# The first stage of a trunk kernel in four quarters of its modulation, and modulated rows in quarters

## The chip, the cores and the metric

The kernel runs on one core of one Trainium2 chip. The metric is the time of one execution on the device in microseconds, as the median of several executions; smaller is better. Beside it stands one execution taken with the hardware profiler.

## The reference

The program computes two layers of a trunk with x of 256 rows and 1024 features (SEQ 256, D 1024) and one vector c of 1024. Every layer has three sub-layers: an FFN, a mixer of three kinds of token mixing, and another FFN. Each sub-layer s is modulated by c and closed by a residual with a layer norm:

```python
sc = silu(c)
mod = (sc @ w_ada[l] + b_ada[l]).reshape(B, 3, 3, D)      # shift, scale, gate of three sub-layers
h = x * (1.0 + scale) + shift                             # modulated rows
gate, up = split(h @ w_up, 2);  y = (silu(gate) * up) @ w_down   # the FFN, hidden width 2816
x = layer_norm(alpha * x + 0.5 * (1.0 + g) * y)           # 1.0 in place of 0.5 for the mixer
```

w_ada[l] is 1024 x 9216, w_up[l, f] is 1024 x 5632, and everything is float32. Before the first FFN can start, the shift and the scale of the first sub-layer are needed: 1024 x 2048 of w_ada[0], multiplied by the vector sc.

## The kernel before

Six stages (two layers of FFN, mixer, FFN) run one after the other. All large products are made on PE from float32 operands that are split in two parts, a high one (`whi`, `hhi`: an ACT copy into the rounded type) and a low one (`wlo`, `hlo`: a DVE subtraction of the high part). Three matmuls (high by high, high by low, low by high) replace one: that is `mm3`.

**Weights.** SP streams all weights in units of 1 MB through a ring of five slots, `wraw`. A unit has two halves of 1024 elements in each partition; a half is split by `split` on ACT and then on DVE. PE counts used halves in `w_used`, and SP waits for that count before it fills a slot again (`free`). In an FFN, the up projection has 11 chunks of 256 gate and 256 up columns. A chunk is two units (four halves q, each two k-tiles of the contraction) and 48 matmuls of 512 columns: two tiles t of 128 rows, eight k-tiles, three matmuls each. The banks of `pg` alternate, so chunk c+2 writes the banks of chunk c. Behind a chunk come `silu` on ACT, `act_mul` on DVE, four transposes on PE (`act_transposes`), and a split of the result (`act_hi`, `act_lo`).

**The order of the work** is written out by hand: each engine has one instruction stream that runs in order, and semaphores tie the streams together. DVE and ACT take the splits, products and accumulations in the order in which the loops list them.

**The opening.** SP loads c and three small tables into `lnw`, then `pro`: the 1024 x 2048 part of w_ada in eight loads of 1 MB with 4 KB pieces, four for the shift and four for the scale, with x behind the second. DVE accumulates the rows of a load into `acc`, with `sc` as the scalar for each partition (L1485, 16 instructions), and after each half of them it transposes and reduces (`column_parts`, L1469 and L1471). PE folds the result (`mod_columns`, L890), DVE makes `modab` (`mod_cols`, L1494, L1495), ACT modulates the transposed x in halves of 512 features for each of two tiles (`modulate`: four instructions at L514, and L518 for the high part), and DVE forms the low part (`h_low`, L1510). Then PE starts its first chunk, half by half for tile 0 and then for tile 1. DVE and ACT make the first three splits (L1522, L532) ahead of that.

**The other stages.** The sums for the later stages' modulation go on beside the FFN and the mixer: POOL loads 512 KB of w_ada at a time into `aw` (L424), DVE accumulates it (`ada`, L1546), one or two to a chunk. At the end of a stage, `norm_stage` on DVE does the residual, the moments and the norm for tile 0 and tile 1; PE transposes the new x (`x_transposes`, L906), and ACT and DVE modulate it by halves as above. PE waits for `h_lo` before each quarter of the contraction, where two quarters share one count.

## Time and profile before

| | |
|---|---|
| median of 3 runs | 1368.32 us (1366.41 to 1368.32) |
| the profiled execution | 1371.43 us, span 1369.7 us |
| granted clock of TensorE, mean | 0.989 |
| PE busy | 1288.1 us, 94% of the span |
| DVE busy | 999.1 us, 73% |
| ACT busy | 659.9 us, 48% |
| DMA moved | 295.22 MB, mean 216 GB/s |

The profile comes from one execution. Busy shares are means over the span and mix stages with different limits; the windows and the chain of waits tell them apart. An instruction's line number is that of the program before, and where a helper issues many operations the tile's name tells them apart: `pg<-whi,hhi` at L927 is a matmul of the up projection, `wlo<-wraw,whi` at L1522 a weight split on DVE.

### The profile page before, as it was taken

How to read it: one execution, taken by the hardware profiler on the slowest of the kernel's cores; microseconds unless marked ns; L12 is line 12 of the kernel's file. 1: busy time of each engine (PE TensorE's matmuls, PEld its weight loads, DVE VectorE, ACT ScalarE, POOL GpSimd, SP SyncE). 2: the span in 40 equal slices, each digit the busy share in tenths (PEclk: the TensorE clock that was granted, in tenths of full speed). 3: DMA queues.
4: the chain of work that ended last, by engine and by line, in shares of the span. 5: the costliest groups of instructions: out<-in, count | busy, mean ns of one | idle time of the engine just before them, and what ended most of it. 6: DMA issues, size and time to landing. Idle time of an engine off the chain costs nothing.

```text
span 1369.7 us, 18373 instructions
## 1 busy us (share of the span) xinstructions
PE 1288.1 (94%) x7252; PEld 1069.0 (78%) x7252; DVE 999.1 (73%) x1252; ACT 659.9 (48%) x974; POOL 124.9 (9%) x218
## 2 busy tenths in 40 slices
PE   1699999899999998999999999989999999899996
PEld 1488887798888777888878888779888877788885
DVE  7677876597776687788667888559777759776545
ACT  0544444566743445445344444356675354544431
POOL 5000001000000011000100000100000001100000
PEclk9999999999999999999999999999999999999999
DMA  9588883766565347888649888467755543795550
GB/s 352 177 279 277 282 284 109 255 220 205 164 201 172 138 143 248 277 280 279 247 143 305 277 277 290 154 197 237 229 164 190 184 153 103 253 286 186 190 186 31
DMA packets 194085, 295.22 MB, mean 216 GB/s; under 512 B 14248, under 2 KB 158160, under 8 KB 194000
## 3 DMA queue, kind: packets, MB, share of 16 engines
q1 hardware_dynamic: 173488, 220.57, 48.3%
q0 software_dynamic: 20512, 73.48, 17.8%
q8 instruction: 57, 0.93, 0.3%
q14 instruction: 28, 0.23, 0.0%
HBM read 292.97 MB, written 1.05 MB: 215 GB/s over the span
## 4 chain that ended last, share of the span: by engine, by line
PE 79%; DVE 10%; ACT 4%; issue 3%; DMA 2%; POOL 1%; SPq 0%; POOLq 0%; ACTq 0%; DVEq 0%
PE pg L927 69%; DVE wlo L1522 2%; PE pt L952 1%; DMA wraw<-in_w_in_dram 1%; ACT lnw L514 1%; DVE acc L1485 1%; ACT whi L532 1%; DMA pro<-in_w_ada_dram 1%; PE pt L1254 1%; PE pt L1241 1%; PE pt L1093 1%; PE pt L1256 1%; DVE gates L1955 1%; DVE x L1630 1%; DVE part_sum L1471 1%
## 5 line engine op out<-in xcount | busy, mean ns | idle before, releaser
L1522 DVE TENSOR_TENSOR wlo<-wraw,whi 128x1024 fp32r<-128x1024 f32 (+1 forms) x408 | 479.7, 1200 | 174.7 <-ACT whi L532 174.4
L532 ACT ACTIVATE whi<-wraw 128x1024 fp32r<-128x1024 f32 (+1 forms) x408 | 405.6, 1035 | 203.6 <-PE pg L927 108.0
L927 PE MATMUL pg<-whi,hhi 128*128 128x512 f32 x1024 | 413.3, 404 | 17.8 <-DVE hlo L1510 12.1
L927 PE MATMUL pg<-whi,hlo 128*128 128x512 f32 x1024 | 402.8, 393 | 0.0
L927 PE MATMUL pg<-wlo,hhi 128*128 128x512 f32 x1024 | 402.6, 393 | 0.0
L927 PEld LDWEIGHTS pg<-whi,hhi 128*128 128x128 f32 x1024 | 194.7, 190 | 63.8 <-DVE hlo L1510 14.3
L927 PEld LDWEIGHTS pg<-whi,hlo 128*128 128x128 f32 x1024 | 194.2, 190 | 42.0
L927 PEld LDWEIGHTS pg<-wlo,hhi 128*128 128x128 f32 x1024 | 194.7, 190 | 38.1 <-issue 0.5
L1546 DVE SCALAR_TENSOR_TENSOR acc<-aw,sc,acc 128x1024 f32<-128x1024 f32 x128 | 163.5, 1278 | 0.0
L424 POOL DMA_DIRECT2D aw<-in_w_ada_dram x128 | 67.9, 531 | 775.3 <-DVE acc L1546 763.7
L927 PE MATMUL pg<-whi,athi 128*128 128x512 f32 x352 | 138.4, 393 | 0.0
L927 PE MATMUL pg<-whi,atlo 128*128 128x512 f32 x352 | 137.1, 389 | 0.0
L927 PE MATMUL pg<-wlo,athi 128*128 128x512 f32 x352 | 137.0, 389 | 0.0
L538 ACT ACTIVATE sg<-pg 128x256 f32<-128x256 f32 x88 | 33.7, 384 | 148.0 <-PE pg L927 148.0
L927 PE MATMUL pg<-hhi,whi 128*128 128x256 f32 (+1 forms) x336 | 96.8, 288 | 1.6 <-DVE wlo L1522 1.4
L927 PE MATMUL pg<-hhi,wlo 128*128 128x256 f32 (+1 forms) x336 | 95.6, 285 | 0.0
L927 PE MATMUL pg<-hlo,whi 128*128 128x256 f32 (+1 forms) x336 | 95.6, 284 | 0.0
L544 ACT ACTIVATE athi<-pt 128x512 fp32r<-128x512 f32 x44 | 26.3, 599 | 116.8 <-PE pt L952 116.8
L927 PEld LDWEIGHTS pg<-whi,atlo 128*128 128x128 f32 x352 | 66.1, 188 | 14.0
L927 PEld LDWEIGHTS pg<-wlo,athi 128*128 128x128 f32 x352 | 66.1, 188 | 13.7 <-issue 0.2
L927 PEld LDWEIGHTS pg<-whi,athi 128*128 128x128 f32 x352 | 66.1, 188 | 13.6 <-issue 0.2
L1535 DVE TENSOR_TENSOR act_t<-sg,pg 128x256 f32<-128x256 f32 x88 | 36.5, 419 | 52.6 <-ACT sg L538 52.4
(325 smaller groups left out, 1311.6 us busy)
## 6 DMA issues: line engine op xcount, KB each, us to landing
wraw<-in_ffn_w_up_dram SPq DMA_DIRECT2D x176, 512.0 KB, 5.6
aw<-in_w_ada_dram POOLq DMA_DIRECT2D x128, 512.0 KB, 4.6
wraw<-in_w_in_dram SPq DMA_DIRECT2D x104, 512.0 KB, 5.0
wraw<-in_ffn_w_down_dram SPq DMA_DIRECT2D x88, 512.0 KB, 4.6
pro<-in_w_ada_dram SPq DMA_DIRECT2D x8, 1024.0 KB, 14.1
wraw<-in_w_branch_dram SPq DMA_DIRECT2D x16, 512.0 KB, 4.2
wraw<-in_w_o_dram SPq DMA_DIRECT2D x16, 512.0 KB, 3.8
lnw<-in_ln_g_dram POOLq DMA_DIRECT2D x5, 512.0 KB, 4.1
```

Source lines behind the costliest of these rows:

```text
L424: pool.dma_start(aw[:, (g % 2) * D:(g % 2 + 1) * D], w_ada[la, k * P:(k + 1) * P, (3 * sa + c) * D:(3 * sa + c + 1) * D]).then_inc(S[f"ada ...
L514: ins = act.activation(lnw[:, t, c * P:(c + 1) * P], pt[:, 2 * t + half, (c % 4) * P:(c % 4 + 1) * P], ACT.Identity, bias=modab[:, 1, c:c ...
L532: act.activation(hi_view(n)[:, 0:size], wraw[:, q, o:o + size], ACT.Copy).then_inc(S["w_hi"], 1)
L538: act.activation(sg[:, t, :], pg[:, 2 * (c % 2) + t, 0:CW], ACT.Silu).then_inc(S["up_silu"], 1)
L544: act.activation(athi[:, 2 * c:2 * c + 2, :], src, ACT.Copy).then_inc(S["act_hi"], 1)
L927: ins = pe.matmul(out_ap, a[i], b[j], start=first and n == 0, stop=last and n == 2, skip_group_check=group)
L952: ins = pe.transpose(pt[:, c % 2, k * SEQ + t * P:k * SEQ + (t + 1) * P], act_t[:, t, k * P:(k + 1) * P], ident[:, :])
L1093: ins = pe.matmul(pt[:, 3, n:n + 1], sqr[:, c * SEQ + t * P:c * SEQ + (t + 1) * P], ones[:, 0:1], start=True, stop=True)
L1241: ins = pe.matmul(pt[r, t, c], gd(t, "ats")[r, c], gd(t, "x")[r, c], start=True, stop=True)
L1522: dve.tensor_tensor(lo, a, hi_view(n)[:, 0:size].bitcast(F32), ALU.subtract).then_inc(S["w_lo"], 1)
L1535: dve.tensor_tensor(act_t[:, t, :], sg[:, t, :], pg[:, 2 * (c % 2) + t, CW:2 * CW], ALU.mult).then_inc(S["act"], 1)
L1546: dve.scalar_tensor_tensor(out=a, in0=aw[:, (g % 2) * D:(g % 2 + 1) * D], scalar=sc[:, k:k + 1], in1=a, op0=ALU.mult, op1=ALU.add).then_in ...
```

## The change

The first stage is rebuilt, and modulated rows are handed over in quarters in all stages.

- w_ada for the first stage is loaded as four quarters of the features. A quarter holds 256 shift and 256 scale columns over the whole contraction, in two groups of two loads with 1 KB pieces. `acc` is not cleared: the first k-tile is written by a multiplication. The bias is added where `modab` is made.
- The columns are made by four matmuls of 128x1 with `ones` (`first_columns`), in place of DVE's transposes and reductions and PE's fold.
- The first two up chunks (`EARLY`) are taken together: behind each quarter of w_ada SP loads the quarter of the contraction of both, 1 MB with 2 KB pieces. PE runs 24 matmuls a quarter, in all four banks of `pg`, and puts the next quarter's columns before the last three of these. The later chunks run as before. The last steps of chunk 0 (its transposes, for one) come inside chunk 2.
- In chunks 4 and 5 DVE takes two accumulations for later stages in place of one at the end of the chunk, since chunk 1's places are gone.
- POOL no longer waits for DVE's memset of `acc`, and it builds masks in `aw` in place of `lnw`. The small tables are loaded to `gatebc`, those of the norms and the convolution behind x.
- `modulate` and `h_low` work on 256 features at a time: two scaled copies, one high part, one low part. PE's waits count quarters.

```diff
+    QUARTERS = 4
+    EARLY = 2
+    QW = D // QUARTERS
+    PRO_IN = [0, 1, 2, 2, 3, 3, 4, 5]
...
+        bias_c = sb("bias_c", [P, 2 * KD])
...
+            sp.dma_start(gatebc[0:8, 384:512], c_in.rearrange("b (k p) -> (b k) p", p=P)).then_inc(S["rows_in"], 16)
+            sp.dma_start(gatebc[0:16, 512:640], b_ada[0:1, 0:2 * D].rearrange("a (k p) -> (a k) p", p=P)).then_inc(S["rows_in"], 16)
+            def ada_quarter(q):
+                for g in (0, 1):
+                    d = pro[:, 2 * q + g, :].rearrange("p (k n c) -> p k n c", k=4, n=2)
+                    for n in (0, 1):
+                        w = w_ada[0, g * 4 * P:(g + 1) * 4 * P, n * D + q * QW:n * D + (q + 1) * QW]
+                        sp.dma_start(d[:, :, n, :], w.rearrange("(k p) c -> p k c", p=P)).then_inc(S[f"pro_in{PRO_IN[2 * q + g]}"], 16)
+            def early_unit(q):
+                d = wraw[:, q, :].rearrange("p (k n c) -> p k n c", k=2, n=2)
+                for n in (0, 1):
+                    w = w_up[0, 0, q * QW:(q + 1) * QW, n * HID:n * HID + EARLY * CW]
+                    sp.dma_start(d[:, :, n, :], w.rearrange("(k p) c -> p k c", p=P)).then_inc(S[f"raw_in{q}"], 16)
+            for q in range(QUARTERS):
+                ada_quarter(q)
+                if q == 0:
                     sp.dma_start(x[:, :, :], x_in[0].rearrange("(t p) d -> p t d", p=P)).then_inc(S["x_in"], 16)
+                    sp.dma_start(gatebc[0:48, 0:128], ln_g.rearrange("l s (k p) -> (l s k) p", p=P)).then_inc(S["x_in"], 16)
+                    sp.dma_start(gatebc[0:48, 128:256], ln_b.rearrange("l s (k p) -> (l s k) p", p=P)).then_inc(S["x_in"], 16)
+                    sp.dma_start(gatebc[0:96, 256:384], conv_w.rearrange("l t (c p) -> (l t c) p", p=P)).then_inc(S["x_in"], 16)
+                early_unit(q)
...
-                    for j in range(NCH):
+                    for j in range(EARLY if (l, f) == (0, 0) else 0, NCH):
...
-            pool.wait_ge(S["acc_zero"], 1)
-            pool.dma_start(acc[0:1, :], b_ada[0:1, 0:3 * D]).then_inc(S["first_row"], 16)
...
+            pool.memset(acc[:, 2 * D:3 * D], 0.0).then_inc(S["clr"], 1)
...
-            pool.wait_ge(S["pro_in2"], 32)
+            pool.wait_ge(S["masks_done"], 1)
+            pool.wait_ge(S["pro_in5"], 32)
             for g in range(2):
                 ada_load(g)
-            pool.wait_ge(S["col_tr"], 2)
+            pool.wait_ge(S["mod_mm"], QUARTERS)
...
+            def modulate_first(q, t):
+                act.wait_ge(S["mod_cols"], q + 1)
+                act.wait_ge(S["ln_xt"], 2 * t + q // 2 + 1)
+                for c in (2 * q, 2 * q + 1):
+                    ins = act.activation(lnw[:, t, c * P:(c + 1) * P], pt[:, 2 * t + c // 4, (c % 4) * P:(c % 4 + 1) * P],
                                          ACT.Identity, bias=modab[:, 1, c:c + 1], scale=modab[:, 0, c:c + 1])
                 ins.then_inc(S["h_f32"], 1)
-                act.wait_ge(S["h_f32"], at("h_f32", n))
-                act.activation(hhi[:, 4 * half:4 * half + 4, t * P:(t + 1) * P],
-                               lnw[:, t, half * 512:(half + 1) * 512].rearrange("p (k s) -> p k s", k=4),
+                act.wait_ge(S["h_f32"], 2 * q + t + 1)
+                act.activation(hhi[:, 2 * q:2 * q + 2, t * P:(t + 1) * P],
+                               lnw[:, t, q * QW:(q + 1) * QW].rearrange("p (k s) -> p k s", k=2),
                                ACT.Copy).then_inc(S["h_hi"], 1)
...
+            def modulate(at, k, t, half):
+                act.wait_ge(S["mod_cols"], at("mod_cols", k + 1))
+                act.wait_ge(S["ln_xt"], at("ln_xt", 2 * (NT * k + t) + half + 1))
+                for quarter in (2 * half, 2 * half + 1):
+                    n = 4 * (NT * k + t) + quarter + 1
+                    for c in (2 * quarter, 2 * quarter + 1):
+                        ins = act.activation(lnw[:, t, c * P:(c + 1) * P], pt[:, 2 * t + half, (c % 4) * P:(c % 4 + 1) * P],
+                                             ACT.Identity, bias=modab[:, 1, c:c + 1], scale=modab[:, 0, c:c + 1])
+                    ins.then_inc(S["h_f32"], 1)
+                    act.wait_ge(S["h_f32"], at("h_f32", n))
+                    act.activation(hhi[:, 2 * quarter:2 * quarter + 2, t * P:(t + 1) * P],
+                                   lnw[:, t, quarter * 256:(quarter + 1) * 256].rearrange("p (k s) -> p k s", k=2),
+                                   ACT.Copy).then_inc(S["h_hi"], 1)
...
-                        for h in range(3):
+                        for q in range(QUARTERS):
+                            modulate_first(q, 0)
+                            split(2 * q)
+                            modulate_first(q, 1)
+                            split(2 * q + 1)
+                        for h in range(4 * EARLY, 4 * EARLY + 3):
                             split(h)
-                        for t in range(NT):
-                            for half in (0, 1):
-                                modulate(counter(None), 0, t, half)
-                    for h in range(3 if first else 4, 7):
-                        split(h0 + h)
-                    for c in range(1, NCH):
+                        for c in range(EARLY - 1):
+                            silu(f, u0, 0, c)
+                            silu(f, u0, 1, c)
+                            act_hi(f, c)
+                    else:
+                        for h in range(4, 7):
+                            split(h0 + h)
+                    for c in range(EARLY if first else 1, NCH):
...
+            pe.transpose(pg[:, 0, 0:KD], gatebc[0:8, 384:512], ident[0:8, 0:8]).then_inc(S["w_used"], 4)
+            pe.transpose(pg[:, 1, 0:2 * KD], gatebc[0:16, 512:640], ident[0:16, 0:16]).then_inc(S["cols_T"], 1)
+            def first_columns(q):
+                d = pg[:, 0, 256:260] if q == 0 else pt[:, 0, 0:4]
+                pe.wait_ge(S["pro"], KD * (q + 1))
+                for part in (0, 1):
+                    for c in (2 * q, 2 * q + 1):
+                        ins = pe.matmul(d[:, 2 * part + c % 2:2 * part + c % 2 + 1],
+                                        acc[:, part * D + c * P:part * D + (c + 1) * P], ones[:, 0:1], start=True, stop=True)
+                ins.then_inc(S["mod_mm"], 1)
...
+            pe.wait_ge(S["fills"], 3)
+            first_columns(0)
+            pe.wait_ge(S["x_in"], 64)
             for t in range(NT):
                 x_transposes(t)
-            pe.wait_ge(S["masks_done"], 1)
-            pe.wait_ge(S["fold"], 1)
-            pe.wait_ge(S["col_red"], 2)
-            mod_columns(pg[:, 0, :])
...
+                def early_chunks():
+                    for h in range(2 * QUARTERS):
+                        q, k = h // 2, h % 2
+                        hi, lo = [w.rearrange("p (n c) -> p n c", n=2) for w in (hi_view(h)[:, :], wlo[:, q, k * 1024:(k + 1) * 1024])]
+                        pe.wait_ge(S["w_lo"], h + 1)
+                        for c in range(EARLY):
+                            w = [v[:, :, c * CW:(c + 1) * CW] for v in (hi, lo)]
+                            for t in range(NT):
+                                if c == 0 and k == 0:
+                                    pe.wait_ge(S["h_lo"], 2 * q + t + 1)
+                                if (c, t, h) == (1, 1, 0):
+                                    pe.wait_ge(S["cols"], 2)
+                                if (c, t, k) == (1, 1, 1) and q + 1 < QUARTERS:
+                                    first_columns(q + 1)
+                                ins = mm3(pg[:, 2 * c + t, :].rearrange("p (n c) -> p n c", n=2), h_part(h, t), w,
+                                          h == 0, h == 2 * QUARTERS - 1)
+                                if h == 2 * QUARTERS - 1:
+                                    if t == 0:
+                                        ins.then_inc(S["up_mm"], 1)
+                                    elif c == 0:
+                                        ins.then_inc(S["early_mm"], 1)
+                        ins.then_inc(S["w_used"], 1)
+                    pe.wait_ge(S["masks_done"], 1)
...
+                            pe.wait_ge(S["h_lo"], at("h_lo", 4 * (NT * (s - 1) + t) + q + 1))
...
+                    first = 3 * l + s == 0
+                    if first:
+                        early_chunks()
+                    else:
+                        first_chunk(h0, s)
+                    for c in range(EARLY if first else 1, NCH):
...
+                            if first and (c, q) == (EARLY, 0):
+                                act_transposes(0)
...
-            dve.memset(acc[:, :], 0.0).then_inc(S["acc_zero"], 1)
...
+            def fold_quarter(q):
+                a = acc[:, 0:2 * D].rearrange("p (n c) -> p n c", n=2)[:, :, q * QW:(q + 1) * QW]
+                for k in range(KD):
+                    n = PRO_IN[2 * q + k // 4]
+                    dve.wait_ge(S[f"pro_in{n}"], 32 * PRO_IN.count(n))
+                    w = pro[:, 2 * q + k // 4, k % 4 * 512:(k % 4 + 1) * 512].rearrange("p (n c) -> p n c", n=2)
+                    if k == 0:
+                        dve.tensor_scalar(a, w, sc[:, 0:1], None, ALU.mult).then_inc(S["pro"], 1)
+                    else:
+                        dve.wait_ge(S["pro"], KD * q + k)
+                        dve.scalar_tensor_tensor(out=a, in0=w, scalar=sc[:, k:k + 1], in1=a,
+                                                 op0=ALU.mult, op1=ALU.add).then_inc(S["pro"], 1)
+            def first_cols(q):
+                src = pg[:, 0, 256:260] if q == 0 else pt[:, 0, 0:4]
+                c = slice(2 * q, 2 * q + 2)
+                dve.wait_ge(S["mod_mm"], q + 1)
+                dve.scalar_tensor_tensor(out=modab[:, 0, c], in0=src[:, 2:4], scalar=1.0, in1=bias_c[:, KD + 2 * q:KD + 2 * q + 2],
+                                         op0=ALU.add, op1=ALU.add).then_inc(S["mod_a"], 1)
+                dve.wait_ge(S["mod_a"], q + 1)
+                dve.tensor_tensor(modab[:, 1, c], src[:, 0:2], bias_c[:, 2 * q:2 * q + 2], ALU.add).then_inc(S["mod_cols"], 1)
+            def h_low_first(q, t):
+                dve.wait_ge(S["h_hi"], 2 * q + t + 1)
+                c = slice(2 * q, 2 * q + 2)
+                dve.tensor_tensor(hlo[:, c, t * P:(t + 1) * P],
+                                  lnw[:, t, q * QW:(q + 1) * QW].rearrange("p (k s) -> p k s", k=2),
+                                  hhi[:, c, t * P:(t + 1) * P].bitcast(F32), ALU.subtract).then_inc(S["h_lo"], 1)
...
-            for u in range(PRO):
-                dve.wait_ge(S[f"pro_in{PRO_IN[u]}"], 16 * PRO_IN.count(PRO_IN[u]))
-                a = acc[:, u // 4 * D:(u // 4 + 1) * D]
-                for k in (0, 1):
-                    row = 2 * (u % 4) + k
-                    if row:
-                        dve.wait_ge(S["pro"], 2 * u + k)
-                    dve.scalar_tensor_tensor(out=a, in0=pro[:, u, k * D:(k + 1) * D], scalar=sc[:, row:row + 1], in1=a,
-                                             op0=ALU.mult, op1=ALU.add).then_inc(S["pro"], 1)
-                if u % 4 == 3:
-                    column_parts(0, u // 4)
...
             def h_low(at, k, t, half):
-                c = slice(4 * half, 4 * half + 4)
-                dve.wait_ge(S["h_hi"], at("h_hi", 2 * (NT * k + t) + half + 1))
-                dve.tensor_tensor(hlo[:, c, t * P:(t + 1) * P],
-                                  lnw[:, t, half * 512:(half + 1) * 512].rearrange("p (k s) -> p k s", k=4),
-                                  hhi[:, c, t * P:(t + 1) * P].bitcast(F32), ALU.subtract).then_inc(S["h_lo"], 1)
+                for quarter in (2 * half, 2 * half + 1):
+                    c = slice(2 * quarter, 2 * quarter + 2)
+                    dve.wait_ge(S["h_hi"], at("h_hi", 4 * (NT * k + t) + quarter + 1))
+                    dve.tensor_tensor(hlo[:, c, t * P:(t + 1) * P],
+                                      lnw[:, t, quarter * 256:(quarter + 1) * 256].rearrange("p (k s) -> p k s", k=2),
+                                      hhi[:, c, t * P:(t + 1) * P].bitcast(F32), ALU.subtract).then_inc(S["h_lo"], 1)
...
-                        for h in range(3):
+                        for q in range(QUARTERS):
+                            fold_quarter(q)
+                            first_cols(q)
+                            if q == 0:
+                                dve.wait_ge(S["cols_T"], 2)
+                                dve.tensor_copy(cols[:, :], pg[:, 3, 0:192]).then_inc(S["cols"], 1)
+                            h_low_first(q, 0)
+                            split(2 * q)
+                            h_low_first(q, 1)
+                            split(2 * q + 1)
+                        for h in range(4 * EARLY, 4 * EARLY + 3):
                             split(h)
-                        mod_cols(True, counter(None), 0, 0)
-                        for t in range(NT):
-                            for half in (0, 1):
-                                h_low(counter(None), 0, t, half)
-                    for h in range(3 if first else 4, 7):
-                        split(h0 + h)
-                    for c in range(1, NCH):
+                        dve.tensor_reduce(fold[:, :], ident[:, :].rearrange("p (q i) -> p i q", q=4), AX.X,
+                                          ALU.add).then_inc(S["cols"], 1)
+                        dve.wait_ge(S["first_row"], 16)
+                        for c in range(EARLY - 1):
+                            act_mul(f, 0, c)
+                            act_mul(f, 1, c)
+                            act_lo(f, c)
+                    else:
+                        for h in range(4, 7):
+                            split(h0 + h)
+                    for c in range(EARLY if first else 1, NCH):
...
-                        if g < done:
-                            ada(g)
-                            g += 1
+                        for n in range(2 if first and c in (4, 5) else 1):
+                            if g < done:
+                                ada(g)
+                                g += 1
```

## Rows read from the trace of the kernel before

**Rows 1.** The page: busy us (share of span) and instructions of each engine.
```profile
PE 1288.1 (94%) x7252; PEld 1069.0 (78%) x7252; DVE 999.1 (73%) x1252; ACT 659.9 (48%) x974; POOL 124.9 (9%) x218
```

**Rows 2.** Windows: length, busy PE, PEld, DVE, ACT, POOL; clock, DMA share, GB/s.
```profile
20.00:30.00 10.00, 0.00 (x0) 0.00 (x0) 9.65 (x8) 0.00 (x0) 3.86 (x6) 1.00 1.03 407
...
65.00:75.00 10.00, 10.00 (x48) 8.29 (x47) 7.30 (x9) 4.79 (x7) 1.08 (x2) 1.00 0.83 256
```

**Rows 3.** Chain of waits, 0 to 120 us: start, us, what.
```profile
2.56 0.43 SPq L267
...
35.61 1.30 DVE acc L1485
...
36.93 1.26 DVE lnw L1469
...
39.42 3.40 DVE wlo L1522 x3
...
43.01 1.51 ACT lnw L514 x4
...
53.70 12.49 PE pg L927 x54
...
66.63 10.91 PE pg L927 x48
```

**Rows 4.** Groups by form, whole span: count | busy us, mean ns | idle before.
```profile
L1522 DVE TENSOR_TENSOR wlo<-wraw,whi 128x1024 fp32r<-128x1024 f32 x400 | 478.6, 1220 | 165.6 <-ACT whi L532 165.3
...
L532 ACT ACTIVATE whi<-wraw 128x1024 fp32r<-128x1024 f32 x400 | 404.5, 1051 | 203.6 <-PE pg L927 108.0 <-DMA wraw<-in_ffn_w_down_dram 57.9 <-DMA wraw<-in_ffn_w_up_dram 28.4
...
L1546 DVE SCALAR_TENSOR_TENSOR acc<-aw,sc,acc 128x1024 f32<-128x1024 f32 x128 | 163.5, 1278 | 0.0
...
L1535 DVE TENSOR_TENSOR act_t<-sg,pg 128x256 f32<-128x256 f32 x88 | 36.5, 419 | 52.6 <-ACT sg L538 52.4
...
L514 ACT ACTIVATE lnw<-pt,modab 128x128 f32<-128x128 f32 x96 | 35.9, 454 | 43.7 <-PE pt L906 38.7 <-DVE modab L1495 5.0
...
L1630 DVE SCALAR_TENSOR_TENSOR x<-x,lnw 128x512 f32<-128x512 f32 x24 | 16.6, 692 | 0.8
...
L1645 DVE TENSOR_SCALAR x<-x,mv,rstd 128x512 f32<-128x512 f32 x24 | 12.0, 544 | 7.7 <-POOL rstd L461 7.7
...
L753 ACT ACTIVATE att<-pt 128x256 f32<-128x256 f32 x10 | 3.8, 380 | 16.0 <-PE pt L1241 16.0
```

**Rows 5.** DMA totals of two stretches: 6 to 30 us, then 32 to 44 us.
```profile
DMA packets 2727, 9.84 MB, mean 410 GB/s; under 512 B 176, under 2 KB 374, under 8 KB 2727
...
DMA packets 4209, 4.18 MB, mean 348 GB/s; under 512 B 128, under 2 KB 4209, under 8 KB 4209
```

**Rows 6.** Timeline of the opening: start, us, what, idle before it and its releaser.
```profile
10.48 5.38 DVE L1485 SCALAR_TENSOR_TENSOR acc<-pro,sc,acc 128x1024 f32<-128x1024 f32 x4 [2.42 <-DMA pro<-in_w_ada_dram]
...
13.07 3.64 PE L906 MATMUL pt<-ident,x 128*128 128x128 f32 x16 [6.14 <-DMA x<-in_x_dram]
...
46.97 0.63 PE L927 MATMUL pg<-whi,hlo 128*128 128x512 f32 x1
47.40 0.63 PE L927 MATMUL pg<-whi,hhi 128*128 128x512 f32 x1
```

**Rows 7.** Timeline and window of one-column matmuls in the mixer, columns as above.
```profile
350.53 4.39 PE L1093 MATMUL pt<-tri,gates 128*128 128x1 f32 x32 [0.82 <-ACT ot L714]
...
354.00:360.00 6.00, 6.00 (x17) 4.88 (x17) 2.50 (x5) 4.72 (x6) 0.54 (x1) 0.50 0.31 87
```

**Rows 8.** Waits of PE, whole span: us in total, times, longest.
```profile
PE pg L927 <- DVE hlo L1510: 12.1, 6, 6.1
...
PE pt L906 <- DVE x L1645: 7.2, 5, 2.5
```

**Rows 9.** Timeline of the first transition, second tile.
```profile
243.44 1.50 ACT L514 ACTIVATE lnw<-pt,modab 128x128 f32<-128x128 f32 x4 [5.82 <-PE pt L906]
...
246.39 0.50 PE L927 MATMUL pg<-whi,hhi 128*128 128x512 f32 x1 [1.19 <-DVE hlo L1510]
```

More of the change, by code:

```diff
@@ L505, in _ @@
             act.wait_ge(S["cols_T"], 1)
[L506 to L514 removed]
+            act.activation(sc[:, :], pg[:, 0, 0:KD], ACT.Silu).then_inc(S["sc_ready"], 1)
```

107 lines of the change are left out of this document (40 added, 67 removed).

## The prediction

> **What bounds the kernel now.** The busy time by engine comes first: PE is busy for 1288.1 of 1369.7 us [rows 1]. PE works through nearly the whole span, so a change pays only where PE waits. The windows of the opening show such a place: PE has 0.00 us of work between 20 and 30 us while DVE has 9.65 and DMA moves 407 GB/s, and between 65 and 75 us PE is full and DVE at 7.30 of 10 [rows 2]. The chain of waits says what fills the opening: the DVE accumulation over w_ada up to 36.9 us, a transpose and a reduction, three weight splits of DVE ahead of the column work, four rounds of modulation on ACT, and then PE without a break from 53.70 us: 54 matmuls, four transposes, 48 matmuls [rows 3]. Those 48 take 10.91 us, 0.227 us each. The two chunks that the change rebuilds hold 48 matmuls each; 18 were done before 53.70, so 72 of 96 are done at 66.63, and chunk 2 starts at 66.63 + 24 x 0.227 = 72.1 us. The other idle place is the five stage transitions: PE's waits list 12.1 us for `hlo` in six waits, the longest 6.1 (the opening), so 1.2 us at each transition, and 7.2 us for `x` [rows 8].
>
> **Part 1: the opening, step by step.** The sum is made against the profiled execution (1371.4 us, span 1369.7), which stood 3.1 us above the median of the runs, 1368.3; I carry the difference over to the median.
>
> *Transfers.* SP's first w_ada issue stood at 2.56 us, behind four small ones [rows 3]; now two are in front, so about 1.7. The first 2 MB had landed by 10.48 [rows 6]. At 410 GB/s 2.1 MB take 5.1 us, so the fixed part is 10.48 - 5.1 = 5.4 us, now 4.5. New pieces of w_ada are 1 KB. The stretch that moved only 1 KB pieces of w_up ran at 348 GB/s, the one of 4 KB pieces at 410 [rows 5]. I take 348 for w_ada, 410 for x, and 380, between both, for the early up units of 2 KB. Landings: quarter 0 at 7.5 and 10.5 us, x 13.1 (with its small followers about 13.6), unit 0 16.4, quarter 1 22.4, unit 1 25.2, quarter 2 31.2, quarter 3 40.0, unit 3 42.8.
>
> The Trainium skill (DMA: Bandwidth & Descriptors, Specifications) puts the smallest transfer that still runs at line rate at 512 B, by which 1 KB pieces would cost nothing. The rows above speak against that here: 348 against 410 GB/s. By the page quarters would land earlier and the sum would be some 1.5 us better.
>
> *One quarter on DVE.* Its steps are in series. Fold: one scalar multiply of 512 (0.54) and seven scaled adds of 512 (0.69, with 0.04 between dependents): 5.7 us [rows 4]. Then PE's four one-column matmuls: 32 of that form took 4.39 us, 0.137 each [rows 7], plus drain and signals 0.85. Two dependent short DVE operations, by the 0.19 us between the third split's end and ACT's start [rows 3] with one more hand-over: 0.4. ACT then does two 128x128 (0.8) and a copy of 256 (0.38), a split (1.05, pitch 0.95), and the same for the second tile [rows 4]. DVE's second split follows ACT's second and ends 5.5 us after ACT's first instruction: 1.1 + 0.95 + 1.1 + 1.05 for ACT, 1.22 for DVE [rows 4]. Sum 5.7 + 0.85 + 0.4 + 5.5 = 12.4 us a quarter. ACT cannot split ahead, for its split stands behind the modulation in its queue. This is what the first stage will be bound by, in place of one fold of all columns: DVE asks PE and ACT four times instead of once.
>
> *The four quarters.* Fold 0 ends at 13.4, its second group having landed at 10.5; the columns are there at about 14.8. PE does x's 16 transposes behind them, 3.64 us [rows 6], then three for the row tables, until 18.6. DVE's copy of these holds it until 19.0; its two splits end at 22.0. Quarter 1 has landed at 22.4, and from there on DVE is later than DMA: quarter 1 ends at 34.9, quarter 2 at 47.3; the last columns stand at 47.3 + 5.7 + 0.85 + 0.4 = 54.3. The last two splits end at 57.7 and 59.8.
>
> *PE behind it.* A quarter is 24 matmuls, 5.5 us at 0.227, under the 12.4. Behind the split at 57.7 the last 24 end at 63.2. But chunk 2 reuses chunk 0's banks and waits for DVE's product, which is queued behind three more splits (to 63.3), the fold of `ident` and its own two operations: 64.4. I take 64.7 for chunk 2's start. The four transposes (0.44) that stood ahead of it now stand inside it. Gain: 72.1 - 0.44 - 64.7 = 7.0 us. If DVE's queue delayed nothing, 63.2: 8.5 us.
>
> *What goes with it at no cost.* DVE loses two transposes and reductions (36.93 to 39.42 us for one pair, so 5.0 [rows 3]), covered in the fold's place. POOL's masks no longer wait for DVE's memset. The double accumulations in chunks 4 and 5 (1.28 us each [rows 4]) lie in DVE's idle 2.7 of 10 us [rows 2]; without that cover they would cost PE up to 2.6. SP's queue waits for the first slot until unit 0 is used, about 29 us, when transfers of the opening are still queued, so the ring never runs dry.
>
> **The clock.** PE's matmuls at 47 us stood 0.43 us apart [rows 6], against 0.227 later: the lower of its two levels, 1.2 GHz, after 6 us without work. After the break ahead of 53.70 it stayed at 2.4. A run of 32 one-column matmuls was followed by a granted clock of 0.50 for 6 us [rows 7]. In the new order PE has breaks of some 3 us between bursts and four such matmuls in each. A burst that begins slow and rises, as the one at 46 us did after eight matmuls, ends at 57.7 + 8 x 0.43 + 16 x 0.227 = 64.8, which DVE's queue hides.
> The Trainium skill (TensorE: Matmul & The Clock Gate, HAM oscillation) warns of just this order: matmuls in bursts with waits between start each burst at the low clock, and it advises contiguous contractions. The row at 47 us agrees. Taken to the end that is rival A, whose number is worked out there from rows.
>
> **Part 2: the five transitions.** ACT's first instruction for the second tile began at 243.44, PE resumed at 246.39 after 1.19 idle [rows 9], so at about 245.2 it had nothing left. With quarters the first is ready after 0.8 + 0.4 (ACT) + 0.42 (DVE) [rows 4] = 1.65 us, at 245.1. Each further quarter needs 1.1 on ACT while PE spends 6 x 0.227 = 1.36 on the one before. So the wait falls by 1.2, less about 0.1 for one more short DVE operation per half between the residuals. Five times 1.1: 5.6 us. Bounds: 0, if DVE's extra fixed parts delay `x` as much as `hlo` gains, and 6.0. ACT's later splits come 0.4 us later, PE's next need of them 1.1 earlier; in the FFN about half a us of room is left by this count.
>
> **Sum.** 7.0 + 5.6 = 12.6 us: 1358.8 for an execution such as the profiled one, 1355.7 for the median.
>
> **Rivals.**
> *A, PE stays at 1.2 GHz through the early chunks.* For: the rows at 47 and 354 us. Against: the short break ahead of 53.70 cost nothing, and a burst of 24 outlasts the eight slow matmuls of 46 us. Then 21 matmuls of 0.43 come before the next column matmuls, 12.4 us behind ACT's start against DVE's 11.2, and a cycle is 13.9 us; the last columns stand at 58.8, the last matmul at 72.4. The opening loses 0.7, the transitions stay: 4.9 us, 1363.4.
> *B, the transitions give nothing*, as the next wait, `x` with 7.2 us, or the splits take it over. For: DVE is the chain there. Against: the first tile's second quarter of ACT ends no later than DVE's splits. 7.0 us: 1361.3.
> *C, slower: w_ada's 1 KB pieces, 36 KB apart, come far slower than w_up's.* No row shows this pattern. Chunk 2 starts 17.4 us behind quarter 3's landing, at 4.5 us + 12.6 MB / rate. The change turns into a loss when that start passes 72.1 - 0.44 + 5.6 = 77.3, which is below 227 GB/s. At half the 348 it would start at 94 us: 17 us slower, 1385. Against: 348 for 1 KB pieces that also lay far apart.
> That the change doesn't do what it says is not to be expected: the matmuls are the same in number.
>
> **How the numbers follow.** Forecast 0.77, A 0.10, B 0.08, C 0.03; 0.02 for others of either sign. Smallest difference that a measurement here can tell: 0.2%, 2.7 us. Faster 0.93 (forecast, A, B less their poorer ends), same 0.04, slower 0.03. Unknown costs run from 63 to 70 us for chunk 2's start (a gain of 8.7 to 1.7) and from 0.8 to 1.2 a transition (4 to 6): gains of 5.7 to 14.7. With some 2 us by which runs differ the range is 1351 to 1364, which takes in A and B.
>
> **What would show it.** Profile after: PE's bursts with DVE's fold pitch near 0.73; first columns near 15 us, last near 54; three quarters about 12.4 apart, with DVE idle only for PE and ACT, not for DMA; chunk 2's first matmul near 64.7, its wait named as DVE's product; the six waits for `hlo` gone but for some tenths at transitions, and `x` still 7 us. It is wrong if DVE waits for w_ada in quarters 2 and 3, if the matmul spacing is 0.43 in the last burst, or if the wait for `x` grew by what `hlo` lost.

## The result, and the profile after

The changed kernel takes 1362.1 us (median of 8 runs, 1360.69 to 1365.33); the kernel before, beside it, 1368.25 (1366.41 to 1372.27). The ratio is 0.9958 with a 95% interval of 0.9948 to 0.9968: 6.1 us less, 4.4 to 7.1 by the interval. Forecast were 12.6 us less, so half of it did not come. The profiled execution stands at 1363.72 us, its span at 1362.0 (before 1369.7), its mean granted clock at 0.980 (before 0.989; over the other runs of the kernel before it lies between 0.977 and 0.993).

Page of the changed kernel, busy us by engine and the granted clock in 40 slices:

```profile
PE 1301.0 (96%) x7277; PEld 1077.8 (79%) x7277; DVE 996.4 (73%) x1294; ACT 664.4 (49%) x998; POOL 122.4 (9%) x219
...
PEclk9799999999899999999999999999989999999998
```

PE has 13 us more of busy time than in [rows 1] for almost the same matmuls. The second slice, 34 to 68 us, was granted 0.7, and a matmul of the up projection takes 0.63 us at the lower clock and 0.39 at the higher (timeline below).

Windows of the changed kernel, columns as in [rows 2]:

```profile
20.00:30.00 10.00, 6.92 (x24) 5.18 (x23) 8.95 (x13) 1.41 (x3) 0.00 (x0) 0.83 1.09 360
60.00:70.00 10.00, 8.24 (x25) 6.58 (x26) 7.34 (x9) 6.12 (x10) 0.48 (x1) 0.66 0.32 103
70.00:80.00 10.00, 10.00 (x50) 8.23 (x49) 6.00 (x8) 5.42 (x8) 0.55 (x1) 1.00 0.63 194
```

Between 20 and 30 us PE works for 6.92 us where it had nothing. But from 60 to 70 us it made 25 matmuls, half of what it makes in the next 10. A quarter's 24 matmuls are called a burst below.

Waits of PE in the changed kernel, as [rows 8]:

```profile
PE pg L979 <- DVE wlo L1620: 14.0, 10, 3.1
...
PE pt L959 <- DVE x L1758: 7.4, 5, 2.5
...
PE pt L935 <- DVE acc L1559: 3.3, 3, 1.2
```

The row for weight splits in the kernel before:

```profile
PE pg L927 <- DVE wlo L1522: 4.3, 7, 1.7
```

No row for `hlo` is left (12.1 us before), and `x` grew by 0.2 only. The wait for `wlo` grew from 4.3 to 14.0 us, up to 3.1 at once: in the opening PE waits for a weight split ahead of each of its bursts.

Chain of the changed kernel, 0 to 120 us, as [rows 3]; a quarter runs from one multiplication (L1556) to the next:

```profile
14.26 1.84 PE pg L935 x8
...
23.38 0.41 DVE acc L1556
...
36.85 0.41 DVE acc L1556
42.48 0.76 DVE acc L1559
...
43.29 1.07 PE pt L935 x8
...
44.77 0.82 ACT lnw L534 x2
...
50.32 0.41 DVE acc L1556
...
56.77 1.07 PE pt L935 x8
...
58.25 0.81 ACT lnw L534 x2
...
60.48 1.24 DVE wlo L1620
61.76 10.99 PE pg L979 x36
...
76.40 10.92 PE pg L979 x48
```

Between 36.85 and 60 us the chain holds DVE, PE's column matmuls, ACT, DVE, and that again; no burst of PE is in it. A cycle is 50.32 - 36.85 = 13.47 us. At 76.40 the second half of chunk 2 starts, behind the transposes of chunk 1. In the kernel before the same point is 66.63 + 10.91 + 0.44 = 77.98 [rows 3]. The whole opening gained 1.6 us in these two executions.

PE's timeline of the changed kernel at the last burst, as [rows 6]:

```profile
61.76 0.79 PE L979 MATMUL pg<-whi,hhi 128*128 128x512 f32 x1 [3.13 <-DVE wlo L1620]
62.35 0.63 PE L979 MATMUL pg<-wlo,hhi 128*128 128x512 f32 x1
...
66.62 0.63 PE L979 MATMUL pg<-whi,hlo 128*128 128x512 f32 x1
67.05 0.45 PE L979 MATMUL pg<-whi,hhi 128*128 128x512 f32 x1
...
69.84 0.40 PE L979 MATMUL pg<-whi,hhi 128*128 128x512 f32 x1
```

Twelve matmuls stand 0.43 us apart, at 1.2 GHz (the granted clock from 62 to 66 us is 0.50), and the others 0.23, at 2.4 GHz (1.00 from 68 us on). The one at 69.84 is the 25th: chunk 2 begins there, with no wait named.

The transitions are seen by the norms at the ends of two neighbouring stages, the first layer's second FFN and the second layer's first FFN. The four uses of `rstd` there, in the kernel before and then in the changed one (durations in ns; first and last start in us):

```profile
L461 POOL TENSOR_TENSOR rstd<-var,mhalf x4: 548/556/564, 697.8 to 899.3; 128x1 f32<-128x1 f32 x4
```

```profile
L482 POOL TENSOR_TENSOR rstd<-var,mhalf x4: 548/554/564, 693.2 to 893.6; 128x1 f32<-128x1 f32 x4
```

From the first to the last 201.5 us became 200.4: 1.1 for the one transition inside. The same for all stages, from the first use of `rstd` at the end of one stage to the first at the end of the next, us:

| stage at whose end the stretch ends | 2, mixer | 3, FFN | 4, FFN | 5, mixer | 6, FFN | sum |
|---|---|---|---|---|---|---|
| before | 270.6 | 195.8 | 191.4 | 269.1 | 195.4 | 1122.3 |
| after | 267.4 | 196.0 | 190.3 | 268.1 | 194.3 | 1116.2 |

So 6.1 us lie here and 1.6 in the opening, 7.7 in all, as the spans differ. They are not five times 1.1. Stage 3 gained nothing, although its wait for `hlo` is gone: behind its transition the granted clock fell for some us, in the kernel before it did not. The window there (columns as in [rows 2]) in the changed kernel, and then in e7, a run of the next section with the same quarters:

```profile
510.90:516.90 6.00, 3.86 (x16) 3.23 (x17) 2.94 (x5) 3.04 (x8) 1.47 (x1) 0.78 0.33 112
```

```profile
513.40:519.40 6.00, 3.89 (x20) 3.02 (x21) 2.90 (x5) 3.05 (x9) 1.46 (x1) 1.00 0.33 112
```

In e7 the same stretch takes 194.7 us, 1.1 less than before. Of the nine profiled kernels with quarters there, the three whose granted clock stayed at 1.00 behind this transition (e3, e5, e7) took 194.7 for stage 3, the six where it fell 195.8 to 196.0. The mixers can't be read as closely: the same nine took 264.9 to 268.4 us for stage 2 and 266.3 to 270.3 for stage 5.

### The profile page after: what moved, and what is told of

It is laid out like the page before. It is cut to its first block, busy times and chain, and to the rows that moved or that the text cites. A ratio compares the mean times of both kernels' runs of the same rounds, so it can differ in the third digit from the quotient of the medians.

```text
span 1362.0 us, 18522 instructions
## 1 busy us (share of the span) xinstructions
PE 1301.0 (96%) x7277; PEld 1077.8 (79%) x7277; DVE 996.4 (73%) x1294; ACT 664.4 (49%) x998; POOL 122.4 (9%) x219
## 3 DMA queue, kind: packets, MB, share of 16 engines
HBM read 292.97 MB, written 1.05 MB: 216 GB/s over the span
## 4 chain that ended last, share of the span: by engine, by line
PE 78%; DVE 12%; ACT 4%; issue 3%; DMA 2%; POOL 1%; SPq 0%; DVEq 0%; POOLq 0%; ACTq 0%
PE pg L979 68%; DVE wlo L1620 3%; PE pt L1004 1%; DVE acc L1559 1%; ACT whi L567 1%; DMA wraw<-in_w_in_dram 1%; PE pt L959 1%; PE pt L1341 1%; PE pt L1328 1%; PE pt L1180 1%; DVE cv L1806 1%; PE pt L1343 1%; DVE gates L2068 1%; DVE acc L1644 1%; DVE x L1743 1%
## 5 line engine op out<-in xcount | busy, mean ns | idle before, releaser
L979 PE MATMUL pg<-whi,hhi 128*128 128x512 f32 x1024 | 417.2, 407 | 15.5 <-DVE wlo L1620 12.6
```

The costliest lines, as they stand in the source:

```text
L979: ins = pe.matmul(out_ap, a[i], b[j], start=first and n == 0, stop=last and n == 2, skip_group_check=group)
```

## The experiments

Stated first: the later quarters give their 5.5 us, and the opening lost 5.4 of its 7.0 to a fold that is longer than counted and to the slow start of each burst. Rivals: the transitions gave less; the loss is DMA's; the quarters gain nothing by themselves. "After" is the changed kernel. The ratios are to the kernel before.

| run | median us (runs) | ratio, 95% interval | chunk 2, second half |
|---|---|---|---|
| before | | 1 | 77.98 |
| after | 1362.1 (8) | 0.9958 (0.9948 to 0.9968) | 76.40 |
| e1_quarters_only | 1366.56 (12) | 0.9985 (0.9975 to 0.9994) | 78.82 |
| e2_opening_only | 1366.75 (11) | 0.9987 (0.9977 to 0.9998) | 76.70 |
| e3_flat_acc | 1364.32 (7) | 0.9969 (0.9957 to 0.9982) | 76.76 |
| e4_fewer_waits | 1361.17 (5) | 0.9945 (0.9932 to 0.9958) | 75.06 |
| e5_busy_pe | 1362.42 (6) | 0.9949 (0.9934 to 0.9963) | 74.08 |
| e6_fold_ahead | 1353.78 (4) | 0.9891 (0.9875 to 0.9907) | 65.23 |
| e7_later_quarters | 1363.53 (5) | 0.9960 (0.9947 to 0.9974) | 77.92 |
| e8_const_scalar | 1361.09 (1) | | 74.12 |
| e9_columns_late | 1363.35 (4) | 0.9956 (0.9940 to 0.9973) | 77.13 |

The last column is the start of the 25th matmul of chunk 2 in the profiled execution, us: the end of the opening. Some of the differences in it are the arrival of the first loads: the first column matmuls, 14.26 in after, began at 15.22 us in e2, 14.85 in e3, 14.34 in e4, 13.50 in e5, 13.80 in e6, 13.55 in e8 and 14.82 in e9. The kernel before took 1368.81 beside e1 to e4, 1369.39 beside e5 to e7, 1369.09 beside e8 and e9.

### Which half of the change gave the gain: e1, e2, e7

e1 is the kernel before with modulation in quarters everywhere, in the old opening too:

```diff
-                for c in range(4 * half, 4 * half + 4):
+                for quarter in (2 * half, 2 * half + 1):
+                    for c in (2 * quarter, 2 * quarter + 1):
```

> The kernel before with one part of the change alone: modulated rows in quarters, at the five transitions and in the old opening too. Theory (the transitions gave what was forecast, the rebuilt opening nearly nothing): PE's wait for hlo falls by 1.2 us at each of the five transitions, and in the opening PE's first matmul comes about 1.2 us earlier, so 6 to 7.3 us are gained, as much as by the whole change (6.1): 1361 to 1362.5 us. Rival (the opening gave half of the gain, the transitions the other half): about 3 us gained, 1365 us.

Measured: 2.2 us less. Its PE waits:

```profile
PE pg L928 <- DVE wlo L1524: 5.9, 7, 3.3
PE pg L928 <- DVE hlo L1512: 4.9, 1, 4.9
```

`hlo` is left only in the opening, 1.2 us shorter there; but then PE meets a split that is 3.3 us late, and the opening ends at 78.82, 0.84 later than before. So in the old opening the quarters cost, and e1 cannot give the size of the transitions. e7 leaves the old opening as it was:

```diff
-                                modulate(counter(None), 0, t, half)
+                                modulate_opening(counter(None), 0, t, half)
```

> The kernel before with quarters at the five later transitions alone, the opening untouched. Theory (each transition gives the 1.1 us by which the wait for hlo falls): 5.5 us gained, 1363.3 us, with no wait for hlo but the opening's 6.1 us. Rival (part of it is given back, by lower clocks behind the gaps or by the next wait): the waits for hlo are gone as well, but only about 3 us are gained, 1366 us, and the granted clock reads below 1 in windows behind a transition where the kernel before had 1.

Measured 1363.53, as the theory had it. Of PE's waits for `hlo` only the opening's is left:

```profile
PE pg L942 <- DVE hlo L1525: 6.1, 1, 6.1
```

The 3.0 us between e1 and e7 are more than the 0.9 by which their openings differ. The profiled executions don't hold the rest: from the end of stage 1 to that of stage 6 e1 takes 1116.1 us and e7 1116.5, as after, so the later quarters gave the same in both. What slowed e1's other runs was not found. The rival of e7, that a lower clock gives part of the gain back, is seen at one transition (0.86 from 1162 to 1172 us in e7, as in after at stage 3), but e2, with halves there, has it too (0.86 from 1165 to 1175). e2 is the reverse: the new opening, halves at the transitions.

```diff
-                for quarter in (2 * half, 2 * half + 1):
+                for c in range(4 * half, 4 * half + 4):
```

> The changed kernel with the five later transitions put back to halves, so that only the rebuilt opening stands. Theory: chunk 2 starts at 69.8 us as in the changed kernel, the wait for hlo is back with 1.2 us at each of five transitions, and the gain over the kernel before is 1.6 us (1366.5 us). Rival (opening and transitions half each): 3 us gained, 1365 us.

Measured 2.1 us less (0.3 to 3.1), and the five waits are back:

```profile
PE pg L978 <- DVE hlo L1606: 5.1, 5, 1.2
```

Nearly the whole gain is thus the later quarters, a few lines of the diff: 5.9 us in e7 (3.6 to 7.3), and some 2 for the rebuilt opening. The two add up to 8.0, not 6.1, which these intervals allow.

### Why a fold takes longer than counted: e3, e4, e8

An accumulation took 752 ns and began 0.855 us after the one before it (0.853 on average over the seven that start from 37.36 to 42.48); the prediction had 692 and 0.73. e3 lays `acc` and w_ada's columns flat instead of as two strided pieces:

```diff
-                a = acc[:, 0:2 * D].rearrange("p (n c) -> p n c", n=2)[:, :, q * QW:(q + 1) * QW]
+                a = acc[:, q * 512:(q + 1) * 512]
```

> The changed kernel with acc laid out by quarters in the first stage, so that the 512 columns of a quarter lie side by side and DVE's accumulation has one run of 512 in place of two of 256 that are 1024 apart. Theory (the form of the operand makes the accumulation slow): the mean of the 28 accumulations falls from 752 ns to about 692, a quarter's cycle from 13.46 us to 13.0, chunk 2's start from 69.8 to about 68.2, and the time by 1.5 us against the changed kernel. Rival (the transfers that run beside it slow DVE): the mean stays at 750 ns and the time stays.

The same group in e3 (0 to 70 us):

```profile
L1559 DVE SCALAR_TENSOR_TENSOR acc<-pro,sc,acc 128x512 f32<-128x512 f32 x28 | 21.1, 752 | 4.2 <-DMA pro<-in_w_ada_dram 1.4
```

The 752 ns stayed, so the layout is not the cause; its median is 2.2 us above after's, with intervals that overlap. e8 puts a constant where the scalar was a column of `sc`, and so leaves that vector out of the sums:

```diff
-                        dve.scalar_tensor_tensor(out=a, in0=w, scalar=sc[:, k:k + 1], in1=a,
+                        dve.scalar_tensor_tensor(out=a, in0=w, scalar=0.125 * k, in1=a,
```

> The changed kernel, but the scalar of the seven scaled adds of a quarter is a constant of the instruction instead of a column of sc; this leaves the vector out of the sums. It tells two causes of the 752 ns apart. Theory, the operand: a scaled add with a column as its scalar costs about 60 ns more than one with a constant, whatever its size (before: L1546 1278 against L1522 1220 for 1024 elements, L1630 692 for 512 with a constant). Then L1559 takes 692 ns, its pitch falls from 0.855 to about 0.80, a fold from 6.5 to 6.1 us, and the last columns come some 1.2 us earlier (three quarters of 0.42). Rival, the transfers that run beside the folds: 752 ns stays.

The group of this line, first in after, then in e8 (0 to 70 us):

```profile
L1559 DVE SCALAR_TENSOR_TENSOR acc<-pro,sc,acc 128x512 f32<-128x512 f32 x28 | 21.0, 752 | 3.7 <-DMA pro<-in_w_ada_dram 0.9
```

```profile
L1559 DVE SCALAR_TENSOR_TENSOR acc<-pro,acc 128x512 f32<-128x512 f32 x28 | 19.4, 692 | 3.3 <-DMA pro<-in_w_ada_dram 0.5
```

The operand it is: 60 ns more with the scalar in a column than with a constant, with the same transfers beside it. The last columns stood at 56.59 in place of 58.25, 1.66 earlier. Three folds of 0.42 are 1.25 of that, as expected; the other 0.41 lie ahead of quarter 1, where the first quarter's second load came 0.44 earlier and its fold was 0.26 shorter.

The Trainium skill (VectorE: DVE Perf Modes, The TRN2 errata) has an fp32 `tensor_tensor` add of N elements take (N + 151) / 0.96 ns, which is 691 at 512. The scaled add with a constant takes the same here (692), the one with a column 60 ns more (752).

e4 takes the second wait from six of a quarter's eight instructions, which ask for a load that is known to be there:

```diff
-                    dve.wait_ge(S[f"pro_in{n}"], 32 * PRO_IN.count(n))
+                    if k % 4 == 0:
+                        dve.wait_ge(S[f"pro_in{n}"], 32 * PRO_IN.count(n))
```

> The changed kernel with the wait for a w_ada group taken once for its four k-tiles, at the first of them, in place of once for each. Theory (a second wait instruction ahead of each accumulation costs DVE about 0.06 us): the spacing of dependent accumulations falls from 0.855 to about 0.80 us, a quarter's cycle by 0.35 us, chunk 2's start by 1.2 us. Rival (the spacing is the accumulation's own latency to the next read): the spacing stays at 0.855 us.

Its chain, last fold and last burst:

```profile
50.30 0.76 DVE acc L1560
51.09 0.76 DVE acc L1560
...
60.90 10.53 PE pg L979 x36
```

The pitch fell from 0.855 to 0.79. The last burst came 0.9 us earlier, against 1.2 expected, and the opening ended 1.3 earlier; the median fell by 0.9, which the runs can't tell from nothing.

### What the slow start of a burst costs: e5

Twelve matmuls into an unused place follow the last column matmuls, so that PE doesn't rest ahead of its last burst:

```diff
+                                    if q == QUARTERS - 2:
+                                        for _ in range(12):
+                                            pe.matmul(pt[:, 2, :].rearrange("p (k s) -> p k s", k=2), hhi[:, 0, 0:P], hhi[:, 0:2, :], start=True, stop=True)
```

> The changed kernel with 12 matmuls of 512 columns into a free bank, whose result nobody reads, behind the last column matmuls, so that PE works through the 3.1 us ahead of its last burst. Theory (the last burst starts at the lower clock because PE idled ahead of it): the burst's first 12 matmuls, 0.43 us apart in the changed kernel, come 0.23 apart; the burst ends about 67.2 us in place of 69.8, but chunk 2 then waits for DVE's product behind three splits and starts near 68.3: 1.5 us gained. Rival (the clock falls because of the one-column matmuls, whatever follows): the first matmuls of the burst stay 0.43 us apart and nothing is gained, or up to 2.5 us lost, where the added matmuls run at the lower clock too.

PE's timeline of e5:

```profile
56.82 2.99 PE L1025 MATMUL pt<-hhi 128*128 128x512 f32 x12
...
60.91 0.50 PE L979 MATMUL pg<-whi,hhi 128*128 128x512 f32 x1 [0.41 <-DVE wlo L1623]
61.25 0.40 PE L979 MATMUL pg<-wlo,hhi 128*128 128x512 f32 x1
...
67.45 0.47 PE L979 MATMUL pg<-whi,hhi 128*128 128x512 f32 x1 [0.81 <-DVE act_t L1636]
```

The burst runs at 0.23 from its start and is done by 66.6, 0.81 us ahead of DVE's product, which now sets chunk 2: 67.45 in place of 69.84. That wait is the one the prediction put there. Of the 2.4 us, 0.85 are an earlier start of the burst, which the edit didn't cause (the first columns were 0.76 earlier already), and 1.5 the clock, granted 1.00 here. The median does not show them: 1362.42, and the interval of its ratio overlaps after's. That the slow start cost the opening some time is shown in the trace; what it is worth in the whole is below what these runs tell.

The Trainium skill (TensorE: Matmul & The Clock Gate, HAM oscillation) advises against matmuls in bursts with waits between them, since each burst then starts at the low clock. The trace agrees: the burst at 61.76 in after starts at 0.43 a matmul, the one at 60.91 in e5 at 0.23.

### Taking PE and ACT out of DVE's way: e6 and e9

In after's cycle of 13.47 us DVE works for some 9.7 (the fold 6.44, two subtractions for the low rows `hlo` 0.7, two splits 2.3, two short operations 0.34) and otherwise waits for the columns and for ACT. e6 is e4 with DVE's fold of the next quarter ahead of the low rows of this one, ACT's splits ahead of the modulation, and PE's column matmuls ahead of a quarter's burst instead of near its end:

```diff
                         for q in range(QUARTERS):
                             modulate_first(q, 0)
-                            split(2 * q)
                             modulate_first(q, 1)
-                            split(2 * q + 1)
+                            for h in range(0 if q == 0 else 2 * q + 2, min(2 * q + 4, 2 * QUARTERS)):
+                                split(h)
...
+                        if k == 0 and 0 < q < QUARTERS - 1:
+                            pe.wait_ge(S["h_f32"], 2 * q + 1)
+                            first_columns(q + 1)
...
                             fold_quarter(q)
-                            first_cols(q)
...
-                            h_low_first(q, 0)
+                            elif q > 1:
+                                h_low_first(q - 1, 0)
+                                h_low_first(q - 1, 1)
                             split(2 * q)
-                            h_low_first(q, 1)
                             split(2 * q + 1)
+                            if q:
+                                first_cols(q)
```

> The kernel of e4_fewer_waits with another order in the opening: DVE folds quarter q+1 before it takes up the low rows of quarter q, ACT and DVE split the next quarter's weights ahead of its modulation, and PE makes the columns of q+1 ahead of its burst for q. The work is the same. Theory (the opening is bound by DVE waiting for PE and ACT in turn, 13.4 us a quarter, not by the arrival of w_ada and not by DVE's own work): the last columns come near 51 us in place of 58 and chunk 2 starts near 60 us in place of 69.8; 9 to 10 us gained against the changed kernel, 1352 to 1354 us. Rival (DMA sets the pace: the last quarter of w_ada or of w_up lands late): chunk 2 does not start before 66 us, DVE's waits name pro or wraw, and 1358 us or more is measured.

Measured 1353.78 us, 1.09% under before: faster than both kernels. DVE's timeline in e6, one cycle, and the chain behind it:

```profile
31.95 5.54 DVE L1563 SCALAR_TENSOR_TENSOR acc<-pro,sc,acc 128x512 f32<-128x512 f32 x7
37.41 0.75 DVE L1580 TENSOR_TENSOR hlo<-lnw,hhi 128x256 fp32r<-128x256 f32 x2
38.08 2.35 DVE L1624 TENSOR_TENSOR wlo<-wraw,whi 128x1024 fp32r<-128x1024 f32 x2
40.35 0.15 DVE L1571 SCALAR_TENSOR_TENSOR modab<-pt,bias_c 128x2 f32<-128x2 f32 x1
40.53 0.16 DVE L1574 TENSOR_TENSOR modab<-pt,bias_c 128x2 f32<-128x2 f32 x1
40.61 0.48 DVE L1560 TENSOR_SCALAR acc<-pro,sc 128x512 f32<-128x512 f32 x1
41.12 5.55 DVE L1563 SCALAR_TENSOR_TENSOR acc<-pro,sc,acc 128x512 f32<-128x512 f32 x7
```

```profile
39.47 7.36 PE pg L979 x24
46.83 1.01 PE pt L935 x8
47.84 13.74 PE pg L979 x60
...
65.23 10.92 PE pg L979 x48
```

DVE has no gap: nothing stands in brackets behind its rows, and the cycle is 41.12 - 31.95 = 9.17 us. PE goes on without a break from 39.47; its 60 matmuls from 47.84 take 0.229 each, so no burst there starts slow. The opening ends 11.2 us earlier than in after, 0.46 of it already at the first columns. That the loads set the pace, the rival, falls with it.

e9 is e6 with the columns back near the end of the burst:

```diff
-                        if k == 0 and 0 < q < QUARTERS - 1:
-                            pe.wait_ge(S["h_f32"], 2 * q + 1)
-                            first_columns(q + 1)
...
-                                if (c, t, h) == (1, 1, 1):
+                                if (c, t, k) == (1, 1, 1) and q + 1 < QUARTERS:
                                     first_columns(q + 1)
```

> The kernel of e6 (fold of quarter q+1 ahead of the low rows of q, splits of ACT ahead of its modulation, one wait for a load), but PE makes the columns of quarter q+1 where the changed kernel has them, ahead of the last three matmuls of quarter q, and not ahead of the first. It tells whether DVE's order alone took the 11 us out of the opening, or the place of the columns too. Theory: both were needed. Low rows of quarter 1 are ready at 37.8 us; 21 matmuls are 4.8 us at 0.227 and 7.2 us if the first twelve run at 0.43, so the columns of quarter 2 come 2.4 to 4.7 us later than DVE's splits end, and those of quarter 3 again: last columns at 54.7 to 59, 1359 to 1363 us. Rival, DVE's order alone decides: last columns at 50 to 51, 1353.8 us again.

DVE's timeline in e9, and the chain behind it:

```profile
46.84 0.16 DVE L1568 SCALAR_TENSOR_TENSOR modab<-pt,bias_c 128x2 f32<-128x2 f32 x1 [5.41 <-PE pt L935]
...
61.04 0.16 DVE L1568 SCALAR_TENSOR_TENSOR modab<-pt,bias_c 128x2 f32<-128x2 f32 x1 [4.93 <-PE pt L935]
```

```profile
53.65 6.57 PE pg L979 x21
60.22 0.80 PE pt L935 x8
...
61.43 0.82 ACT lnw L534 x2
```

DVE now waits 5.41 and 4.93 us for the columns: a burst begins only behind the next fold, and the columns behind 21 of its matmuls. The last columns, at 61.4, stand later than in after even, and the gain of e6 is gone; the rival, DVE's order alone, falls. The 54.7 to 59 expected were too low by 2.4: 1.0 is a later start than e6's, and the fold of the next quarter stands behind the late columns as well, which I had not counted in full. Whether e6 would do as well without ACT's new order, or with the early columns alone in after's order, was not tried.

## Why the prediction was wrong, by its own steps

1362.1 lies inside the range of 1351 to 1364, near its upper end. The forecast was 12.6 us = 7.0 (opening) + 5.6 (transitions). The transitions gave 5.9 in e7 (6.1 between the two profiled executions); the opening gave 1.6 in the trace and 2.1 in e2 (0.3 to 3.1).

- *Part 2, the transitions: right in size.* `hlo` went from 6.0 us at them to no row, `x` from 7.2 to 7.4. Where the granted clock is the same on both sides, a transition gained the 1.1 forecast: stage 3 in e7, stages 4 and 6 in after. For the two mixers the 1.1 is not shown singly, and at stage 3 a lower clock took it back in after's profiled execution, which the prediction had not counted. Rival B, that they give nothing, falls with e7.
- *Transfers: right where it mattered.* After the first quarter DVE waits for no load of w_ada in the chain, and rival C did not come.
- *The columns: mis-sized.* Four one-column matmuls were put at 0.85 us with drain, by 32 of that form in 4.39 us [rows 7]. But those 32 are records, two for each of the 16 matmuls that the program has there, as the four of a quarter stand as x8: eight records at 0.137 are 1.10 us, and 1.05 to 1.07 were measured in the later quarters of after. At 14.26 they took 1.84, as much as at 37.63 in e6, where the granted clock was 0.50. The granted clock on record reads 1.00 at 14 to 16 us, and also in the kernel before at 46 to 49, where matmuls stood 0.43 us apart; at these two places, one of which the prediction called 1.2 GHz, the lower level is read from the durations alone. DVE's two splits end at 23.4, not 22.0, so quarter 1 starts 1.0 later than the 22.4 of its landing.
- *"One quarter on DVE", 12.4 us: the step that failed.* It was 13.47. The mechanism is as described, DVE asking PE and ACT in series, and each term can be read in the chain: fold 43.29 - 36.85 = 6.44 for 5.7; columns 44.38 - 43.29 = 1.09 for 0.85, by the records; the short operations 0.39 for 0.4; ACT's start to the second split 5.55 for 5.5. The fold took its duration from the row nearest in size, L1630, whose scalar is a constant: 60 ns too little, seven times (e8). And I counted the hand-over from one semaphore, where each add waits for two: 0.065 us each (e4). [Rows 4] held the warning: the accumulation L1546, whose scalar is a column, takes 1278 ns for 1024 elements, the subtraction L1522 of the same size, which has no scalar, 1220.
- So the last columns stood at 58.25, not 54.3: 1.0 from quarter 1's start, 2 x 1.0 from the two cycles, 1.0 from the last fold and columns.
- *"The clock": the second step that failed.* A slow start was foreseen, with eight slow matmuls, hidden behind DVE's queue. It was twelve, and the burst itself ended last: 69.84 - 61.76 = 8.08 us, for the 7.07 of eight slow and sixteen fast. Chunk 2 began 5.1 us later than forecast: 3.9 from the columns, 1.2 from the clock. DVE's product, forecast to be last, was so only in e5.
- *Rival A* (1363.4) is nearest in time, but its mechanism wasn't this one: each burst began slow and rose, and DVE did not wait for PE's burst; PE waited for DVE's fold ahead of the columns (3.3 us in three waits). e9 shows columns that wait behind PE's burst, as A described, in another order.

What the prediction did not weigh: it took the written order of DVE, PE and ACT as given and summed it. The series of hand-overs, 13.47 us for some 9.7 of DVE's work, was the thing to see; e6 takes it away (and, as e4 does, six waits of a fold, 0.4 us a cycle) and brings 8.3 us more by the medians, 9.5 when each kernel is taken against the kernel before that ran beside it.

## What to carry to other kernels

When one engine's loop asks two others in series, the cycle is the sum of all hand-overs; put the next round's independent work ahead of each answer, and move the asked work to where its input is ready. e9 shows that the first without the second brought nothing here; the second alone was not run. Take a duration from a row with the same kinds of operands, not only the same size, check how many records one instruction leaves in a row, and count each wait of an instruction. A finer hand-over of what the next stage needs first, some 1.1 us a transition, was worth more here than the rebuilt opening.

## What was not expected of the hardware

- A scaled add whose scalar is a column of a tile takes 752 ns for 512 elements, with a constant 692.
- A second wait ahead of a DVE instruction, though long satisfied, cost 0.065 us between dependent instructions (start to start 0.855 us against 0.79).
- A burst behind 3.13 us without work ran twelve matmuls at 1.2 GHz before it rose; one behind 0.41 us, with PE busy before that, ran at 2.4 GHz at once.
- The same transition, with 2.52 us without work on PE and then its transposes, was followed by a granted clock of 0.78 in one execution (after) and of 1.00 in another (e7); the stage behind it took 196.0 us and 194.7.
- A float32 matmul of one column leaves two records in the trace: four take 1.05 to 1.07 us (after), and 1.84 at a granted clock of 0.50 (e6).
